# A two-layer decoder trunk: the order in which a mixture of experts takes its wide and its paired narrow experts

**Profiler page.** The page is one execution under the profiler, slowest core; times in us unless marked ns, Lnnn a source line. Parts: engine busy times, 40 slices in busy tenths (PEclk is TensorE's granted clock), DMA queues, the critical chain, the costliest instruction groups (busy, mean ns, idle before and its releaser), DMA issues. The chain is left out here.

```text
span 2216.4 us, 30271 instructions
## 1 busy us (share of the span) xinstructions
PE 1977.6 (89%) x11237; PEld 1260.0 (57%) x11237; DVE 951.6 (43%) x2308; ACT 701.8 (32%) x1765; POOL 458.6 (21%) x619
## 2 busy tenths in 40 slices
PE   6999859999989988959999858999999998998987
PEld 3444435655587656545655535666666457675664
DVE  3896874433252211104223486666665126211111
ACT  4013655531111111112122575766776111111111
POOL 0001003321022212110000254554454001221211
PEclk9999969999989999989999888999999998999999
DMA  5000011132568999863000200001000515799993
GB/s 219 0 0 0 0 32 36 39 119 85 233 231 326 377 364 369 314 218 56 1 0 0 80 1 11 11 11 49 11 21 11 205 64 233 270 361 379 362 335 120
DMA packets 80888, 307.77 MB, mean 139 GB/s; under 512 B 18352, under 2 KB 23495, under 8 KB 63846
## 3 DMA queue, kind: packets, MB, share of 16 engines
q1 hardware_dynamic: 66342, 272.23, 31.7%
q0 software_dynamic: 14400, 33.59, 6.1%
HBM read 276.75 MB, written 47.89 MB: 146 GB/s over the span
## 5 line engine op out<-in xcount | busy, mean ns | idle before, releaser
L1112 POOL TENSOR_SCALAR nsaatt_probs<-nsaatt_probs,nsaatt_inv,trunk_gates_or_logits 128x384 f32<-128x384 f32 (+7 forms) x256 | 186.5, 742 | 201.4 <-DVE nsaatt_inv L1139 201.4
L1125 DVE CUSTOM_DVE_ANT_0 nsaatt_probs<-nsaatt_scores,trunk_arena 128x384 f32<-128x384 f32 (+7 forms) x256 | 151.3, 629 | 87.7 <-PE nsaatt_scores L1031 87.4
L1766 DVE TENSOR_TENSOR experts_sig<-experts_gu_ps,experts_sig 128x256 f32<-128x256 f32 x50 | 21.2, 425 | 372.1 <-ACT experts_sig L1720 372.1
L1083 ACT ACTIVATE nsaatt_probs<-nsaatt_probs,nsaatt_bias 128x384 f32<-128x384 f32 (+7 forms) x256 | 169.4, 669 | 11.8 <-DVE nsaatt_bias L1134 11.7
L1591 PE MATMUL experts_gu_ps<-experts_x_cols,ahead 128*128 128x128 f32 x1408 | 161.8, 276 | 5.5 <-ACT experts_x_cols L1715 5.5
L1591 PEld LDWEIGHTS experts_gu_ps<-experts_x_cols,ahead 128*128 128x128 f32 x1408 | 159.1, 192 | 12.1 <-issue 12.0
L1031 PE MATMUL nsaatt_scores<-layer_k_cols,trunk_x_rows 64*128 64x384 f32 (+3 forms) x640 | 131.1, 521 | 15.7 <-DVE nsaatt_top L1125 12.8
L1041 PE MATMUL nsaatt_turn<-trunk_ident,nsaatt_probs 128*128 128x128 f32 x912 | 123.8, 279 | 23.7 <-POOL nsaatt_probs L1112 6.0
L1720 ACT ACTIVATE experts_sig<-experts_gu_ps 128x256 f32<-128x256 f32 x50 | 19.2, 384 | 379.4 <-PE experts_gu_ps L1591 242.1
L1041 PEld LDWEIGHTS nsaatt_turn<-trunk_ident,nsaatt_probs 128*128 128x128 f32 x912 | 97.2, 140 | 57.5 <-issue 36.7
L2250 PE MATMUL nsain_q_ps<-trunk_arena,l1b_h_cols 128*128 128x512 f32 x256 | 111.7, 594 | 0.0
(11 more groups left out here) (444 smaller groups left out, 3774.6 us busy)
## 6 DMA issues: line engine op xcount, KB each, us to landing
ahead<-in_moe_w_gate_dram SPq DMA_DIRECT2D x34, 1024.0 KB, 12.0
ahead<-in_moe_w_up_dram SPq DMA_DIRECT2D x34, 1024.0 KB, 16.4
ahead<-in_moe_w_down_dram SPq DMA_DIRECT2D x34, 1024.0 KB, 22.7
trunk_arena<-in_moe_w_gate_dram SPq DMA_DIRECT2D x10, 1024.0 KB, 7.5
trunk_arena<-in_moe_w_up_dram SPq DMA_DIRECT2D x10, 1024.0 KB, 14.1
trunk_arena<-in_moe_w_down_dram SPq DMA_DIRECT2D x10, 1024.0 KB, 23.2
moe_w<-in_moe_w_gate_dram SPq DMA_DIRECT2D x10, 1024.0 KB, 9.6
moe_w<-in_moe_w_up_dram SPq DMA_DIRECT2D x10, 1024.0 KB, 14.5
```

The costliest lines, as they stand in the source:

```text
L1083: act.activation(part(s, r, h), part(s, r, h), ACT.Exp, bias=bias[:, b, i:i + 1], scale=steps[s]["scale"][h], accum_out=total[:, b, i:i + ...
L1112: pool.tensor_scalar(part(s, r, h), part(s, r, h), inv[:, s % BUFS, i:i + 1], 1.0 if gate is None else gate[h], ALU.mult, ALU.mult).then_i ...
L1125: dve.tensor_tensor_reduce(part(s, r, h), scores_of(s, r, h), br["mask"], 1.0, -3e38, ALU.add, ALU.max, top[:, s % BUFS, i:i + 1]).then_in ...
```

**Starting point.**

- median of 3 runs: 2223.14 us (2219.01 to 2225.81)
- the profiled execution: 2218.28 us, span 2216.4 us, mean granted clock 0.953
- PE busy: 1977.6 us, 89% of the span
- PEld, DVE, ACT, POOL busy: 1260.0, 951.6, 701.8, 458.6 us
- DMA, hardware queue q1 (weights among it): 272.23 MB, 31.7% of 16 engines over the span
- DMA, software queue q0 (gathers and adds): 33.59 MB, 6.1%

**Computes.**

```python
def expert_block(args):
    toks, wts, e = args
    rows = x_pad[toks]
    y = (jax.nn.silu(rows @ w_gate[e]) * (rows @ w_up[e])) @ w_down[e]
    return y * wts[:, None]
...
out = jax.ops.segment_sum(ys.reshape(R, D), row_tok, num_segments=T + 1)[:T]
```

**Change tried.** After each paired unit one wide unit follows where two did. The wide units that are left over are put at the end, so that units 18 to 24 are all wide.

```diff
     for n in range(len(pairs)):
-        take = 2
+        take = 1
         units += pairs[n:n + 1] + wide[:take]
         wide = wide[take:]
-    return units
+    return units + wide
```

**Forecast.** Weight loads were taken to bound each mixture's middle, PE alone the end. Mixtures +4.7 and +5.8, clock +2.4, layer 1's input weights -1.4 gave +11.5 us on 2223.14: 2234.6, range 2219 to 2252.

**Outcome.** Change in run time: +0.35%.

The changed kernel takes 2229.19 us (median of 8 runs, 2226.12 to 2231.6), the kernel before 2220.56 us in the same comparison (8 runs, 2218.01 to 2225.81). The ratio is 1.0035, 95% interval 1.0024 to 1.0046: slower by 7.8 us (5.3 to 10.2). Forecast were +11.5 us, and 2219 to 2252.

What follows compares the result with a forecast made beforehand.

Steps and rivals of the forecast that it cites:

- The bound: Each mixture: weight loads set the pace in the middle, PE alone from the last paired unit on.
- The start: Units n = 0 to 8: unit 6 would not wait; unit 8 would wait 2.1 us for load 11, at 740.1.
- the prediction's signs: Waits at n = 8 to 16 only, load 23 near 862 and 2100, DMA idle most of layer 1's last 25 us.
- The middle: n = 8 to 16: four DMA-bound cycles of 30.5 us in layer 0, 30.1 in layer 1; load 23 at 862.1 and 2099.8.
- (a): Middle of each mixture: gaps vanish, cycles take 29.0 us, the change is free, 2221.8 us; chance 0.18.
- (b): Middle of each mixture: transfers run at the best rate seen, faster, 2216.2 or 2209 us; chance 0.09.
- (c): Middle of each mixture: lost prefetch depth makes more gaps, 2264 us, or 2250 half way; chance 0.13.
- (d): Middle of each mixture: weights cease to bind and PE runs without waits, about 2168 us; chance 0.02.
- The end: n = 16 to 24: PE-bound, 70.1 us to n = 22 plus 38.9 us; layers end +4.7 and +5.8 us.
- The clock: Paired product of n = 16, slowed after its wait: half the price, +1.2 us a layer, ends 0 and 2.9.
- Layer 1's weights: Layer 1's input weights, loaded late in layer 0, would go out earlier and shorten the wait for adds: -1.4 us.
- The DMA's rate: Middle cycle of 10.8 MB: 24.8 us at the skill's 435 GB/s ceiling, about 2188 us total; 30.2 us at 358.

Runs made afterwards that it cites:

- half_before: The kernel before with loads 6 to 31 bringing only half of each weight matrix, order unchanged; 2166.37 us, ratio 0.9767.
- after_warm: The changed kernel with 24 unused transposes ahead of the wait for the weights of n = 16 in each layer; 2229.66 us, ratio 1.0031 to the kernel before.
- sixth_after: The changed kernel with loads 6 to 31 a sixth smaller (half of the down matrix); 2195.15 us, ratio 0.9881 to the kernel before.
- pairs_last_warm: The kernel before reordered to two wide units then a paired one, plus 24 unused transposes ahead of n = 21's wait; 2220.91 us, ratio 0.9991.
- pairs_last: The kernel before with each paired unit behind its two wide ones, so each layer's last unit is paired; 2215.43 us, ratio 0.9982.

**Why the prediction was right.**

**The bound.** That the weights set the pace up to the last pair, and PE alone from there, is shown by the half loads (with no waits the order costs nothing) and by the loads less a sixth (8.2 and 11.2 us a layer, 8 to 12 forecast).

**The start.** Unit 6 did not wait for load 8. Unit 8 waited 3.46 us, forecast 2.1, and started at 741.94, forecast 740.1. After n = 16 no unit waited for weights in either layer, and the DMA share over the last 25 us of layer 1's mixture (2190.7 to 2215.7) is 0.18, as the prediction's signs had it.

**The middle.** Load 23 was forecast for 862.1 and came at 862.3. That it came so near is in part luck: it started 1.8 us late, and the four cycles were 1.6 us shorter than forecast. From load 11 it took 120.4 us in four cycles, 30.1 each, where 30.5 stood in the sum; in layer 1 PE's start of n = 8 to that of n = 16, 1986.45 to 2106.57, is 120.1 us, 30.0 a cycle. Two terms of a cycle were mis-sized and nearly cancelled. A unit's gathers and adds cost 19.7% of 120.5 us over 8 units, 2.97 us and not 2.75. They moved 6.03 MB / 8 = 0.75 MB a unit, against 9.29 / 13.5 = 0.69, at the same 3.9 to 4.0 us for a MB. So a paired unit moves more rows than a wide one of the middle, and the mean of P W W was too low for P W. The pure work is 39.28 MB in 97.2 us, 7.79 us a load, so 3 x 7.79 + 2 x 2.97 = 29.3 us a cycle, and the gaps shrank from 5% to under 3%.

**The rivals.** (a) had no gaps and load 23 at 856.1. The gaps shrank only half of the way, and load 23 came 6 us later than that; (a) also leaves out the clock's price in its sum. (b) needs four fast cycles on end: layer 1 had one of 26.4 us (n = 10 to n = 12, 2020.64 to 2047.07), right behind one of 34.2 us (1986.45 to 2020.64), which is as slow as the worst cycle of (c). Neither came four times, and the mean was 30.0. The argument held against (b) was misread: its three fast loads landed between 806.86 and 834.2, behind the 9.22 us wait and not in it, and POOL issued gathers at 818.30 and 829.98. Against (c) is also the DMA share of 1.01. (d) falls with the landings too; its 2168 us are reckoned from the profiled execution, and from the median, as the other rivals are, it is about 2173. half_before, where the weights do not bind, took 2166.37.

**The end.** 70.1 + 38.9 = 109.0 us were forecast from n = 16 on at full clock, and 107.7 us were measured (after_warm). The term that was mis-sized is the 11.68 us for each unit of the tail: the wide ones follow at 11.45. With the slowed product it was 110.0 us in layer 0.

**The clock.** Half the price, +1.2 us a layer, was taken; it was 2.4 and 1.5. In layer 0 the waits of n = 10 to 16 were 4 to 5 us and not 7, because the slowed product took the rest, as the text allowed. In layer 1 they were 1.16 to 10.30 us, which was not forecast; a product behind the short ones was not slowed.

**Layer 1's weights.** -1.4 us were taken and -1.1 came (4.83 for 5.97).

**The sum.** +5.4 and +5.0 us in the mixtures and -1.1 behind them are +9.3, against +11.5 forecast and +7.8 (5.3 to 10.2) timed. The forecast time, 2234.6, is 5.4 us above the measured one; 2.6 of these are the kernel before, whose median came down to 2220.56 with eight runs.

**The DMA's rate.** In the changed kernel 377 GB/s is the mean from load 11 to load 23. The ceiling of 435 GB/s that the Trainium skill gives (DMA: Bandwidth & Descriptors, Where 436 GB/s comes from) was not reached, and the share of about 358 for one core was exceeded. That 10.8 MB at 358 GB/s give the right 30.2 us is a coincidence: a cycle moved 11.3 MB, at 377.

**What to carry to other kernels.**

Where a queue of loads and an engine are near balance, moving the units that need many loads forward and the cheap ones to the end is not neutral: the engine waits in front, and the engine-bound rest behind the last such wait is longer. Add up both: the landing of the last load that is waited for, and the work that follows it; and look whether the loads ever idle. How much an order costs depends on how near the balance is, and it can rise when the loads get smaller.

**What had not been expected of the hardware.**

The length of the wait does not say whether the next product is slowed. In sixth_after n = 10 took 8.78 us after a wait of 2.42 us, and in pairs_last_warm n = 15 took 8.77 us after 2.04 us, in place of 7.09. After 2.61 us (pairs_last, n = 18) and 2.57 us (before, layer 1, n = 16) the product took 7.09. PE's timelines of pairs_last_warm (n = 15) and of the kernel before (n = 16 of layer 1), the first six matmuls of the one and the first of the other:

```profile
828.71 2.83 PE L1603 MATMUL experts_gu_ps<-ahead,experts_x_cols 128*64 128x512 f32 x6 [2.04 <-issue]
```

```profile
2083.05 0.61 PE L1603 MATMUL experts_gu_ps<-ahead,experts_x_cols 128*64 128x512 f32 x1 [2.57 <-issue]
```

In the changed kernel each wait from 3.37 to 10.30 us was followed by a product that took 1.4 to 2.9 us more, with no order between the two: 2.9 behind 3.46 us and 1.8 behind 10.30. The granted clock over the stretch from 741.9 to 862.4 was 0.91, a mix of its two levels (2.4 and 1.2 GHz).
